# Sums of squares, block-by-block waits and the last norm at the end of a transformer layer on eight cores

## The edit

Three edits, all in the last stage.

- `add_squares` goes. VectorE adds the eight squared blocks into a new tile `squares_total` (`add_to_total`, seven additions for each norm, waiting for the squares and for the addition before), and TensorE makes one product of ones with that total (`sum_total`): for the first norm behind up product 1, for the last behind gate product 7. `own_mean` goes too: the root on ScalarE reads the bank with scale 1/D and epsilon as its bias, from a column that VectorE sets once.
- The three whole-set waits go. The first product of up, down and gate waits for each block of its operand ahead of the matmul that reads it (`made`).
- GpSimd multiplies all eight blocks of `y` by the gain as they come. VectorE then multiplies three blocks at a time by rms, in two instructions in place of six.

```diff
@@ -1428,6 +1428,7 @@
             xres = sb("x_own", [P, KD, OWN])
             ple = sb("ple_projected", [P, KD, OWN])
             r = sb("rms", [P, 2, OWN])
+            total, eps = sb("squares_total", [P, OWN]), sb("eps_column", [P, 1])
             up = sb("hidden_relu", [P, 4, OWN])
             hid = sb("hidden", [P, FF // P, OWN])
             sq = hid[:, 0:KD, :]
@@ -1443,8 +1444,10 @@
             res_sq = [sem(f"h_squared{x}") for x in range(2)]
             y_gain, y_done_pool = sem("y_times_gain"), sem("y_scaled_by_pool")
             last_sq = sem("last_blocks_squared")
+            res_total = [sem(f"h_squares_added{x}") for x in range(2)]
             res_sum = [sem(f"h_squares_summed{x}") for x in range(2)]
-            res_mean, res_root, res_rstd = sem("h_mean"), sem("h_root"), sem("h_rstd")
+            eps_set = sem("eps_set")
+            res_root, res_rstd = sem("h_root"), sem("h_rstd")
             hg_done, hid_done = sem("h_times_gain_done"), sem("hidden_done")
             ple_mul, ple_added, y_done = (sem("ple_gate_" + n) for n in ("times_ple", "added", "y_scaled"))
 
@@ -1483,7 +1486,7 @@
                         sp.wait_ge(kv_out[x], sum(STORED[g] for g in GROUPS if BUF[g] == x))
                     for lo, hi in ((0, 3), (3, BY_DVE), (BY_DVE, KD)):
                         if hi <= BY_DVE:
-                            sp.wait_ge(y_done, hi)
+                            sp.wait_ge(y_done, 2 if lo else 1)
                         else:
                             sp.wait_ge(y_done_pool, 1)
                         sp.dma_start(o["y"].rearrange("p (k n) -> p k n", k=KD)[:, lo:hi, :], sg[:, lo:hi, :]).then_inc(y_out, 16)
@@ -1493,10 +1496,10 @@
                 def _(pool):
                     pool_steps(pool, SCHED[CUT:])
 
-                    for d in range(BY_DVE, KD):
+                    for d in range(KD):
                         pool.wait_ge(ple_added, d + 1)
                         nc.gpsimd.tensor_scalar(sg[:, d, :], y[:, d, :], gains[:, G_FIN + d:G_FIN + d + 1], None, ALU.mult).then_inc(y_gain, 1)
-                    pool.wait_ge(y_gain, KD - BY_DVE)
+                    pool.wait_ge(y_gain, KD)
                     pool.wait_ge(res_rstd, 2)
                     own = slice(BY_DVE, KD)
                     nc.gpsimd.tensor_tensor(sg[:, own, :], sg[:, own, :], r[:, 1, :].unsqueeze(1).broadcast_to((P, KD - BY_DVE, OWN)), ALU.mult).then_inc(y_done_pool, 1)
@@ -1504,8 +1507,9 @@
                 @block.scalar
                 def _(act):
                     def own_root(x):
-                        act.wait_ge(res_mean, x + 1)
-                        nc.scalar.activation(r[:, x, :], r[:, x, :], ACT.Sqrt).then_inc(res_root, 1)
+                        act.wait_ge(eps_set, 1)
+                        act.wait_ge(res_sum[x], 1)
+                        nc.scalar.activation(r[:, x, :], NS[x][:, 0:OWN], ACT.Sqrt, scale=1.0 / D, bias=eps[:, :]).then_inc(res_root, 1)
                     act_steps(act, SCHED[CUT:])
                     nc.scalar.preload_act_table_set("sqrt_and_others")
                     for d in range(KD):
@@ -1528,20 +1532,32 @@
 
                 @block.vector
                 def _(dve):
-                    def own_mean(x):
-                        dve.wait_ge(res_sum[x], 1)
-                        nc.vector.tensor_scalar(r[:, x, :], NS[x][:, 0:OWN], 1.0 / D, EPS, ALU.mult, ALU.add).then_inc(res_mean, 1)
+                    def own_rstd(x):
                         dve.wait_ge(res_root, x + 1)
                         nc.vector.reciprocal(r[:, x, :], r[:, x, :]).then_inc(res_rstd, 1)
                         dve.wait_ge(res_rstd, x + 1)
+
+                    def add_to_total(x, d):
+
+                        if x == 1 and d >= KD - 2:
+                            dve.wait_ge(last_sq, d - KD + 3)
+                        else:
+                            dve.wait_ge(res_sq[x], d + 1)
+                        if d > 1:
+                            dve.wait_ge(res_total[x], d - 1)
+                        nc.vector.tensor_tensor(total[:, :], sq[:, 0, :] if d == 1 else total[:, :], sq[:, d, :], ALU.add).then_inc(res_total[x], 1)
                     dve_steps(dve, SCHED[CUT:])
+                    nc.vector.memset(eps[:, :], EPS).then_inc(eps_set, 1)
                     for d in range(KD):
                         step = ("out", d)
                         full(dve, step)
                         nc.vector.tensor_tensor(h[:, d, :], product_bank(step), h[:, d, :], ALU.add).then_inc(product_read(step), 1)
                         was_read(dve, step)
                         nc.vector.tensor_scalar(hg[:, d, :], h[:, d, :], gains[:, G_MLP + d:G_MLP + d + 1], None, ALU.mult).then_inc(hg_done, 1)
-                    own_mean(0)
+                        if d > 1:
+                            add_to_total(0, d - 1)
+                    add_to_total(0, KD - 1)
+                    own_rstd(0)
                     for f in range(FF // P):
 
                         full(dve, ("up", f))
@@ -1563,9 +1579,13 @@
 
                             dve.wait_ge(ple_added, d + 1)
                             nc.vector.tensor_tensor(sq[:, d, :], y[:, d, :], y[:, d, :], ALU.mult).then_inc(last_sq, 1)
-                    own_mean(1)
-                    for d in range(BY_DVE):
-                        nc.vector.scalar_tensor_tensor(sg[:, d, :], y[:, d, :], gains[:, G_FIN + d:G_FIN + d + 1], r[:, 1, :], ALU.mult, ALU.mult).then_inc(y_done, 1)
+                        if d > 1:
+                            add_to_total(1, d - 1)
+                    add_to_total(1, KD - 1)
+                    own_rstd(1)
+                    dve.wait_ge(y_gain, BY_DVE)
+                    for lo, hi in ((0, 3), (3, BY_DVE)):
+                        nc.vector.tensor_tensor(sg[:, lo:hi, :], sg[:, lo:hi, :], r[:, 1, :].unsqueeze(1).broadcast_to((P, hi - lo, OWN)), ALU.mult).then_inc(y_done, 1)
 
                 @block.tensor
                 def _(pe):
@@ -1574,24 +1594,21 @@
                         if n >= 0:
                             was_read(pe, list(LINEAR)[n])
 
-                    def product(step, first_tile, blocks, operand):
+                    def product(step, first_tile, blocks, operand, made):
 
                         product_free(step)
                         for k in range(blocks):
+                            if step[1] == 0:
+                                pe.wait_ge(made, k + 1)
                             if k % KD == 0:
                                 w, done, count = tile(first_tile + k // KD)
                                 pe.wait_ge(done, count)
                             last = nc.tensor.matmul(product_bank(step), w[:, (k % KD) * P:(k % KD) * P + P], operand[:, k, :], start=k == 0, stop=k == blocks - 1)
                         last.then_inc(l_full, 1)
 
-                    def add_squares(x, d):
-                        if x == 1 and d >= KD - 2:
-                            pe.wait_ge(last_sq, d - KD + 3)
-                        else:
-                            pe.wait_ge(res_sq[x], d + 1)
-                        last = nc.tensor.matmul(NS[x][:, 0:OWN], ones[:, :], sq[:, d, :], start=d == 0, stop=d == KD - 1)
-                        if d == KD - 1:
-                            last.then_inc(res_sum[x], 1)
+                    def sum_total(x):
+                        pe.wait_ge(res_total[x], KD - 1)
+                        nc.tensor.matmul(NS[x][:, 0:OWN], ones[:, :], total[:, :], start=True, stop=True).then_inc(res_sum[x], 1)
                     pe_steps(pe, SCHED[CUT:])
 
                     for x in range(2):
@@ -1609,23 +1626,15 @@
                             at = (d % 2 * 4 + n) * P
                             last = nc.tensor.matmul(product_bank(step), w[:, at:at + P], oT[:, k, :], start=n == 0, stop=n == 3)
                         last.then_inc(l_full, 1)
-                        if d >= 2:
-                            add_squares(0, d - 2)
-                    pe.wait_ge(hg_done, KD)
                     for f in range(FF // P):
-                        product(("up", f), T_UP + f, KD, hg)
-                        if f < 2:
-                            add_squares(0, KD - 2 + f)
-                    pe.wait_ge(hid_done, FF // P)
+                        product(("up", f), T_UP + f, KD, hg, hg_done)
+                        if f == 1:
+                            sum_total(0)
                     for d in range(KD):
-                        product(("down", d), T_DOWN + 4 * d, FF // P, hid)
-                    was_read(pe, ("down", KD - 1))
+                        product(("down", d), T_DOWN + 4 * d, FF // P, hid, hid_done)
                     for d in range(KD):
-                        product(("gate", d), T_GATE + d, KD, h)
-                        if d >= 2:
-                            add_squares(1, d - 2)
-                    for d in range(KD - 2, KD):
-                        add_squares(1, d)
```

(2 more changed lines are left out.)

## The computation

```python
def _rmsnorm(x, g):
    xf = x.astype(jnp.float32)
    y = xf * lax.rsqrt(jnp.mean(xf * xf, axis=-1, keepdims=True) + RMS_EPS)
    return (y * g.astype(jnp.float32)).astype(x.dtype)
...
    h = h + o @ w_out
    hn = _rmsnorm(h, g_mlp)
    h = h + jnp.square(jax.nn.relu(hn @ w_up)) @ w_down
    h = h + jax.nn.sigmoid(h @ w_ple_gate) * (p_l @ w_ple_proj)
...
    y_prompt = _rmsnorm(hp, g_final)
    y_sample = _rmsnorm(hs, g_final)
```

## The kernel as it stood

| what | value |
|---|---|
| median of 3 runs | 455.38 us (454.58 to 457.71) |
| profiled execution, its own time | 455.42 us |
| its span, first to last instruction of the slowest core (core 2) | 453.6 us |
| spans of the eight cores | 445.2 to 453.6 us |
| mean granted TensorE clock of the cores | 0.980 to 0.994 of full |

### Profiler output for the unedited kernel

The page is one execution under the profiler, slowest core; times in us unless marked ns, Lnnn a source line. Parts: engine busy times, 40 slices in busy tenths (PEclk is TensorE's granted clock), DMA queues, the critical chain, the costliest instruction groups (busy, mean ns, idle before and its releaser), DMA issues. The chain is left out here.

```text
span 453.6 us, 8223 instructions; the slowest of 8 cores (445.2 to 453.6 us)
## 1 busy us (share of the span) xinstructions
PE 429.6 (95%) x3469; PEld 401.1 (88%) x3469; DVE 156.9 (35%) x324; ACT 125.4 (28%) x272; POOL 52.9 (12%) x70
## 2 busy tenths in 40 slices
PE   8898999999999999999989969999999999999993
PEld 7798999898999888799967858999999999999992
DVE  3567354546453542353333324332111100000024
ACT  4564240737221434122224323322111100000022
POOL 0011654200122000100452000000000000000002
PEclk9898999999999999999989998999999999999998
DMA  7973988410034010003400189567888828788501
GB/s 198 282 260 90 298 271 201 146 48 0 14 126 163 6 46 1 15 1 140 156 14 7 54 226 366 192 200 261 269 261 274 285 94 284 267 263 296 185 1 52
DMA packets 25924, 71.60 MB, mean 158 GB/s; under 512 B 3648, under 2 KB 9896, under 8 KB 25888
## 3 DMA queue, kind: packets, MB, share of 16 engines
q1 hardware_dynamic: 22672, 64.79, 43.8%
q0 software_dynamic: 2976, 6.22, 4.7%
q10 hardware_dynamic: 240, 0.07, 0.1%
HBM read 69.43 MB, written 3.32 MB: 160 GB/s over the span
## 5 line engine op out<-in xcount | busy, mean ns | idle before, releaser
L1060 PE MATMUL projected<-w_values_hi,x_hi 128*128 128x256 f32 (+3 forms) x240 | 70.8, 295 | 5.2 <-DVE x_lo L813 2.7
L1061 PE MATMUL projected<-w_values_lo,x_hi 128*128 128x256 f32 (+3 forms) x240 | 68.8, 287 | 0.0
L1062 PE MATMUL projected<-w_values_hi,x_lo 128*128 128x256 f32 (+3 forms) x240 | 68.6, 286 | 0.0
L1584 PE MATMUL scores<-h_times_gain,weight_ring 128*128 128x144 f32 x512 | 63.3, 286 | 0.5 <-DVE h_times_gain L1543 0.5
L1584 PE MATMUL scores<-hidden,weight_ring 128*128 128x144 f32 x512 | 63.0, 286 | 0.8 <-ACT hidden L1518 0.8
L1584 PEld LDWEIGHTS scores<-hidden,weight_ring 128*128 128x128 f32 x512 | 62.8, 190 | 1.0 <-ACT hidden L1518 1.0
L1584 PEld LDWEIGHTS scores<-h_times_gain,weight_ring 128*128 128x128 f32 x512 | 62.9, 190 | 0.7 <-DVE h_times_gain L1543 0.7
L1060 PE MATMUL projected<-x_hi,w_keys_hi 128*128 128x260 f32 x192 | 55.1, 287 | 0.0
L1062 PE MATMUL projected<-x_hi,w_keys_lo 128*128 128x260 f32 x192 | 54.2, 282 | 0.0
L1061 PE MATMUL projected<-x_lo,w_keys_hi 128*128 128x260 f32 x192 | 54.2, 282 | 0.0
L1060 PEld LDWEIGHTS projected<-w_values_hi,x_hi 128*128 128x128 f32 (+1 forms) x240 | 43.5, 181 | 7.9 <-issue 2.9
(11 more groups left out here) (236 smaller groups left out, 604.4 us busy)
## 6 DMA issues: line engine op xcount, KB each, us to landing
weight_ring<-w_up SPq DMA_DIRECT2D x32, 512.0 KB, 4.8
weight_ring<-w_down SPq DMA_DIRECT2D x32, 512.0 KB, 5.5
weight_ring<-w_v SPq DMA_DIRECT2D x8, 512.0 KB, 3.8
work<-x_rows SPq DMA_DIRECT2D x8, 512.0 KB, 10.8
weight_ring<-w_q SPq DMA_DIRECT2D x8, 512.0 KB, 6.8
weight_ring<-w_out SPq DMA_DIRECT2D x8, 512.0 KB, 10.1
weight_ring<-w_ple_gate SPq DMA_DIRECT2D x8, 512.0 KB, 6.0
weight_ring<-w_k SPq DMA_DIRECT2D x6, 512.0 KB, 6.1
```

Of the source, the lines that this page charges most:

```text
L1060: nc.tensor.matmul(out, ah, bh, start=first, stop=False)
L1061: nc.tensor.matmul(out, ah, bl, start=False, stop=False)
L1062: return nc.tensor.matmul(out, al, bh, start=False, stop=last)
L1584: last = nc.tensor.matmul(product_bank(step), w[:, (k % KD) * P:(k % KD) * P + P], operand[:, k, :], start=k == 0, stop=k == blocks - 1)
```

## On the chip

New time over old: 0.9884, so faster.

The changed kernel takes 450.6 us, the median of four runs, where the kernel before takes 456.0 in the same comparison: ratio 0.9884, 95% interval 0.9852 to 0.9915. One of the four took 465.9 us with two cores at a granted clock of 0.92; the ratio leaves it out, the others took 450.11 to 451.05. The forecast was 450.1 us with a range of 448.7 to 452.6. The profiled execution took 450.11 us (span 448.3, core 6); that of before took 455.42.

A forecast was written before the change was run, and what follows sets the result against it. TensorE was taken to bound the kernel up to the last gate product, then a serial chain over five engines. -2.94 - 2.5 + 0.08 = -5.36 us from 455.42 gave 450.1 us, range 448.7 to 452.6.

The forecast's parts named there:

- Products with ones, 2.94 us: TensorE's row, out to gate products: 12 products with ones of 0.245 us each leave it, 2.94 us less.
- The three waits, 2.5 us: TensorE's stalls for the last block of `hg`, `hid` and `h`: 0.7, 1.0 and 0.6 us idle, all go, 2.5 us.
- My allowance of 0.07 us a wait: At each of the three stalls, idle time understated by 0.07 us: a load is booked 190 ns, the next comes after 122.
- Cover of the first up product: Up product 0: VectorE, at 1.00 us a block, falls 0.15 us behind against a margin of 1.0 us; costed at nothing.
- the rival in which VectorE sets the pace: Out stage: a VectorE block takes 1.25 us, up product 0 stands 0.9 us, 451.0 us; chance 0.17 together with small losses.
- The new waits ahead of matmuls: First up, down and gate products: 45 more matmuls with a wait cost 0, bounds 0 to 0.5 us.
- Two additions and GpSimd's hold, 1.00 us: Behind the last gate product: two dependent additions, +0.68 us, and GpSimd's gain holding back the first, +0.32 us.
- The rival without any exclusion (449.3 us): At the end VectorE and GpSimd don't shut each other out: end 0.79 us shorter, 449.3 us; chance 0.15.
- The mean folded into the root, 0.34 us: Last norm: VectorE's scaling by 1/D and epsilon goes, -0.34 us; the root with scale and bias stays at 0.32.
- The scalings, 1.72 us: Last scalings by rms: two of 0.61 us, GpSimd's hold of 0.47 and 0.03, 1.72 us for 2.30, -0.58.
- The end in sum: Everything behind the last gate product: 0.68 + 0.32 - 0.34 - 0.58 = 0.08 us slower.
- The border of 1%: Whole kernel: 1% is 4.55 us, border 450.83 us; faster by over 1% given 0.64, within 1% 0.32, slower 0.04.

The follow-up runs named there:

- the combined version: Changed kernel with the eighth square sent to TensorE as a second product with ones and all scaling on VectorE: 449.66 us, 0.9826 of the kernel before.

## Looking back

### Why the prediction came out as it did

- *Products with ones, 2.94 us.* As forecast: 2.70 for eleven of them alone, 0.245 for the twelfth once the waits had gone too.
- *The three waits, 2.5 us.* 2.44 measured alone: 2.13 of standing still and 0.1 for each start from it. My allowance of 0.07 us a wait came near, but for another reason than I gave, loads booked longer than their pitch.
- *Cover of the first up product.* Right that it holds, wrong in both sizes: a VectorE block takes 0.77 us and not 1.00, since independent instructions here start 0.21 us apart, and the cover is 0.7 and not 1.0 us. With 0.2 us of slack at each block, the rival in which VectorE sets the pace was further away than it looked.
- *The new waits ahead of matmuls.* Free as forecast; 528 more change the stretch by at most 0.01 us.
- *Two additions and GpSimd's hold, 1.00 us.* This is the step that failed: 0.63 measured. The first addition overlaps the square and costs 0.22 us, the second 0.41; GpSimd holds nothing back. I had carried the hold from its two-input scaling over to its one-input gain, and read the gain's 0.75 us as a sign of it, when that was GpSimd waiting. The rival without any exclusion (449.3 us) had the additions right and the scalings wrong.
- *The mean folded into the root, 0.34 us.* 0.22 measured: the root over the bank with a column as bias takes 0.38 us for 0.32, and starts 0.08 us behind the product, where VectorE started 0.02 behind it.
- *The scalings, 1.72 us.* Measured 1.72, by two errors that cancel: the second takes 0.52 us undisturbed and not 0.61, and GpSimd makes it 0.59 longer and not 0.47.
- *The end in sum.* Forecast 0.08 us slower, measured 0.18 faster to the last scaling. That the total still agreed to a few hundredths (5.36 and 5.34) is luck: it owes 0.2 us to how late the last store landed on the core that was profiled.
- *The border of 1%.* It stood inside the likeliest case in the forecast (450.83 against 450.1), and it stands inside the interval now: the gain is 1.2%, and 0.85% is not excluded.

On the Trainium skill's rule (SBUF — State Buffer, "Who interferes with whom"): it says that a VectorE instruction with two SBUF inputs and a GpSimd instruction that reads SBUF shut each other out, by order of issue. The scalings agree, 1.11 us beside GpSimd for 0.52 alone. The gains do not: there GpSimd was issued first (440.49 against 440.65), reads SBUF, and VectorE went ahead. VectorE's square, of 440.43, was still under way then, but with the same order (435.77, 435.82, 436.00) the two-input gain did hold the addition. For the one-input form here the measurement decides.

### What to carry to other kernels

Where one engine streams without a break, price a change by its records in the chain times their pitch, and the stalls by the idle time of its weight loads; both held here to a tenth of a us. Wait for an operand block by block: a flag long set costs nothing that shows on TensorE, a break costs 0.1 us more than it lasts, and the cover is the time to the last block less what the producer still has to do. At a serial end, ask of each neighbour instruction whether it needs the result of the one ahead (0.34 to 0.41 us) or not (0.22), keep the last block out of any sum that VectorE must close, and keep two-input GpSimd work away from the end of the chain.

### What I had not expected of the hardware

**The clock can fall in the new wait.** The prediction added nothing for TensorE's 2.3 us of waiting ahead of the last product. On the profiled core that was right. On core 1 of the changed kernel's second profile it was not; the timeline, and the windows of TensorE alone with the granted clock behind the count:

```profile
434.46 0.76 PE L1611 MATMUL turned<-squares_total,ones 128*128 128x144 f32 x2 [2.04 <-DVE squares_total L1548]
435.33 0.38 ACT L1512 ACTIVATE rms<-turned,eps_column 128x144 f32<-128x144 f32 x1 [1.27 <-PE turned L1611]
435.74 1.05 DVE L1537 RECIPROCAL rms<-rms 128x144 f32<-128x144 f32 x1 [1.33 <-ACT rms L1512]
```

```profile
433.00:434.00 1.00, 0.00 (x0) 1.00 0.00 0
434.00:435.00 1.00, 0.54 (x2) 0.79 0.00 0
435.00:436.00 1.00, 0.23 (x1) 0.50 0.00 0
```

The product took 0.76 us for 0.51, the granted clock fell from full (2.4 GHz) to half (1.2 GHz) in it, and the reciprocal came 1.28 us behind its start for 1.02: the 0.25 us that the prediction had priced and left out. TensorE had done nothing since the last gate product, two us before.

Of the 72 cores in the nine profiles with this wait, in which TensorE was idle for 2.0 or 2.3 us, six show the stretch longer, by 0.05 to 0.34 us, and on each of the six the granted clock had fallen by 0.33 us behind the product's start; on the other 66 it fell 0.45 us or more behind it. Of the 40 cores in the five profiles in which TensorE was idle for only 0.8 or 0.9 us ahead of its last products, the two of the combined version among them, none does. The Trainium skill (TensorE: Matmul & The Clock Gate, Part 1) says that an idle array falls back to 1.2 GHz; the traces agree on all cores, and on six of them it came in time to cost something.

**GpSimd's form decides who waits.** One input: GpSimd 0.89 us for 0.64, VectorE undisturbed. Two inputs, same moment: GpSimd 0.55 us for 0.43, VectorE 0.24 us late. The two forms differ in length too, and the second input was read in steps of zero; which of these makes the difference I did not try.

**Late stores.** In the run with three more additions the last store landed 2.9 to 3.1 us behind its issue, for 2.0 to 2.2 in the changed kernel, and the end behind the last scaling was 3.7 to 3.9 us on all eight cores for 2.8 to 3.1. A fetch of instructions stands in that stretch on all eight, as it does on no core of the changed kernel or of the run with two additions. That this fetch is the cause is not shown.
